# One Trainium2 core, two transformer blocks and a two-layer recurrent and block-attention model: reordering of the opening, of DVE's queue in the first attention, of the up granules and of the close

## The chip, the cores and the metric

The kernel runs on one core of one Trainium2 chip, as one program. The metric is the device time of an execution in microseconds (us). Each engine of the core has its own queue, worked off in order: TensorE (PE) multiplies, VectorE (DVE) and ScalarE (ACT) do elementwise work, GpSimd (POOL) some of it and transfers, SyncE (SP) issues the loads. They are held together by semaphores alone.

## The reference, cut to what matters

x has 256 rows of 1024 values in float32. The first model is one layer, the second two layers:

```
hn = rmsnorm(x);  proj = hn @ w_in                      # 3816 columns
o_a = sparse attention: scores of an index branch choose the 64 largest keys of a row, 8 heads
o_b = latent attention, 8 heads
h = x + (sigmoid(g_a) * (o_a @ w_branch_a) + sigmoid(g_b) * (o_b @ w_branch_b)) @ w_out
u = causal_conv3(rmsnorm(h) @ w_up);  h += (silu(gate) * val) @ w_down    # 2 x 2816 columns
h = rmsnorm(h)
h += hgrn2(rms_norm(h)); h += swiglu(rms_norm(h))       # 2 x 2816 columns
h += moba(rms_norm(h));  h += swiglu(rms_norm(h))
out = rms_norm(h)
```

## The kernel before, in words

All weights pass through a ring of three places in granules of up to 128 x 2048 values (up to 1 MB). SP loads granule n into `raw` as soon as `lo_ready` says that granule n - 3 has been split. ACT rounds it to `w_hi` (`hi(n)`, L548; it also needs `products_done` of granule n - 3), DVE subtracts to get `w_lo` (`lo(n)`, L1112), and PE multiplies three times: high operand by high weights, high by low, low by high. The operands are kept in the same two parts, `x_hi` and `x_lo` (together `x_both`), and `hid_hi` and `hid_lo`. So the order in which the program writes the calls of an engine is the order of its work, and each list (`act`, `dve`, `pe`, `pool`, `sp`) is written out by hand.

**Opening.** PE warms up with matmuls that nobody reads (`keep_busy`, L1980), turns x (`turn_x`, L1985), then does `first_product` (L2031 high, L2036 low) on granules 0 and 1 while ACT (L644 to L650) and DVE (L1216 to L1222) still make the operands. Granule 0 comes in two transfers of 256 rows. POOL first issues `pos_i` and `table`, then does two powers (`inverse_rms(0)`), then issues three more transfers.

**First attention.** Sixteen units u (0 to 7 latent, 8 to 15 sparse), in pairs. Per unit: PE scores, DVE `maxima` (L1369), ACT `exps` (L582), DVE `probs` (L1379, L1385), PE turns the probabilities (L2175), ACT copies them, PE takes the values (L2221). Between them PE does half granules of gate and branch products (`filler`), ACT their `hi`, DVE their `lo` (in `hidden1`), and DVE also the choice of the keys: eight times `largest` (L1334, L1337), then `choose_keys` (L1341 to L1343). `gate_branch_b` (L1428) and `gate_branch_a` (L1502, L1505) free banks and make the operand of w_out. `bounds` prepares constants for a later stage.

**The three feed-forward blocks** (`ffn0`, `ffn1`, `ffn2`; f = 0, 1, 2). Eleven pairs p of 256 gate and 256 value columns. A pair has two up granules, A (`half` 0, banks 0 and 1) and B (`half` 1, banks 2 and 3), and one down granule D. Up granules are taken by `feature_both`: a high part (L1929: 16 matmuls of 512 columns, `x_both` against `w_hi`; needs `hi_ready`) and a low part (L1934: 16 of 256 columns, `x_hi` against `w_lo`; needs `lo_ready`), then `products_done`. PE's order from pair 2 on: up(2), down(1), up(3), down(2), ... up(8), down(7), up(9), up(10), down(8), down(9), down(10). Pairs 2 to 7 run in a hardware loop of three turns by two. `up(p)` waits, before the high part into a half's banks, for `up_taken` of pair p - 1 and the same half; `down(p)` waits for `hlo_ready`, the hidden low part.

What ACT and DVE do for a pair is `post` and `after_down`. In ffn0, ACT: `take(p, 0)` (L826, waits for the products of A), `post_hi(p - 1)` (L860), `hi`, `conv_start(p, 0)` (L838), `take(p, 1)` (waits for B), `hi`, `conv_start(p, 1)`, then `hi`, `silu(p)` (L852). DVE: `take(p, 0)` (L1529, behind ACT's), `post_lo(p - 1)` (L1567), `lo`, `conv_taps(p, 0)` (L1541), `take(p, 1)`, `lo`, `conv_taps(p, 1)`, then `lo`, `hidden(p)` (L1561). In ffn1 and ffn2 there are no taps: `take(p, 0)`, `lo`, `take(p, 1)`, `lo`, `hidden(p)`, `post_lo(p)`. None of these lists is touched by the change.

**Close.** The last down granule is multiplied tile by tile (`by_tile`): (t, c) is a half of 128 rows and a half of 512 columns, each in its bank. DVE adds each tile to h (`add_last`, L1824), ACT squares it (L1094, L1096), DVE makes the variance (L1828, L1830), POOL the power, DVE and ACT scale, and the four quarters are stored.

## Time and profile before

| | us |
|---|---|
| time, median of 3 runs (lowest to highest) | 995.26 (995.1 to 996.19) |
| the profiled execution | 994.3 |
| its span, which the trace covers | 992.5 |
| busy in it: PE, weight loads (PEld), DVE, ACT, POOL | 979.6, 849.0, 668.9, 543.9, 42.9 |

All times below are of the one profiled execution, in us from the start of its span. Matmuls are pipelined: a matmul's shown length is its own, and the next starts before it ends, so a group of n is read by the distance of the starts. A row of the timeline has start, length, engine, line, operation, output and inputs, shapes, count, and in brackets how long the engine stood idle ahead of it and who released it.

### The profile page before, as it was taken

The page shows a single profiled execution, that of the slowest core. Times are in us where ns is not written, and L with a number is a line of the kernel's source. Part 1 is how long each engine was busy: PE and PEld are TensorE (multiplying, and loading weights), DVE is VectorE, ACT ScalarE, POOL GpSimd, SP SyncE. Part 2 cuts the span into 40 slices and gives each one's busy share as a digit, 9 for nine tenths or more (in the row PEclk, how much of TensorE's full clock was granted, in tenths as well). Part 3 has the DMA queues.
Part 4 walks back from the last instruction along what each step waited for, and adds up shares of the span by engine and source line. Part 5 has one row for each costly group of instructions (what it writes and reads, how often), then busy time and mean ns, then how long its engine had stood idle before and what let it go on. Part 6 is the DMA issues. An engine that isn't in the chain of part 4 may idle for free.

```text
span 992.5 us, 15723 instructions
## 1 busy us (share of the span) xinstructions
PE 979.6 (99%) x6364; PEld 849.0 (86%) x6364; DVE 668.9 (67%) x880; ACT 543.9 (55%) x707; POOL 42.9 (4%) x68
## 2 busy tenths in 40 slices
PE   9999999999999999999999999999999999999997
PEld 8887777898888888887889888888899898888886
DVE  5688877688777787777667565656645566555564
ACT  6777763476565665735455545454555555444452
POOL 1210000000000005000000000000000000000000
PEclk9999999999999999999999999999999999999999
DMA  9353435466555545754437656565553446656541
GB/s 308 102 195 124 134 130 191 150 221 216 198 186 195 182 158 179 250 157 144 143 114 258 203 193 203 193 199 188 191 170 127 166 132 216 207 173 208 172 167 43
DMA packets 121427, 175.89 MB, mean 177 GB/s; under 512 B 3183, under 2 KB 89786, under 8 KB 121370
## 3 DMA queue, kind: packets, MB, share of 16 engines
q1 hardware_dynamic: 119004, 168.82, 51.9%
q0 software_dynamic: 1600, 5.09, 1.7%
q10 hardware_dynamic: 766, 1.16, 0.5%
q8 instruction: 42, 0.69, 0.3%
q14 instruction: 15, 0.12, 0.0%
HBM read 173.82 MB, written 1.25 MB: 176 GB/s over the span
## 4 chain that ended last, share of the span: by engine, by line
PE 70%; issue 19%; DVE 6%; ACT 2%; DMA 1%; POOL 1%; SPq 0%; POOLq 0%; DVEq 0%; ACTq 0%
PE ps L1882 19%; PE ps L1929 16%; PE ps L1903 10%; PE ps L1934 8%; PE ps L1919 5%; PE ps L1947 3%; DVE w_lo L1112 2%; PE ps L1955 2%; DMA raw<-in_w_in 1%; PE ps L2388 1%; PE ps L1998 1%; ACT work L582 1%; PE ps L2449 1%; PE ps L2031 1%; ACT w_hi L548 1%
## 5 line engine op out<-in xcount | busy, mean ns | idle before, releaser
L1112 DVE TENSOR_TENSOR w_lo<-raw,w_hi 128x2048 fp32r<-128x2048 f32 (+3 forms) x160 | 361.4, 2262 | 125.3 <-ACT w_hi L548 124.9
L548 ACT ACTIVATE w_hi<-raw 128x2048 fp32r<-128x2048 f32 (+3 forms) x161 | 302.6, 1881 | 64.3 <-PE ps L1882 44.9
L1929 PE MATMUL ps<-x_both,w_hi 128*128 128x512 f32 x992 | 236.0, 390 | 0.0
L1929 PEld LDWEIGHTS ps<-x_both,w_hi 128*128 128x128 f32 x992 | 183.8, 188 | 36.6
L1934 PEld LDWEIGHTS ps<-x_both,w_lo 128*128 128x128 f32 x992 | 127.2, 191 | 4.8
L1934 PE MATMUL ps<-x_both,w_lo 128*128 128x256 f32 x992 | 128.7, 283 | 0.0
L826 ACT ACTIVATE work<-ps 128x512 f32<-128x512 f32 x66 | 39.4, 596 | 148.3 <-PE ps L1934 132.5
L1882 PE MATMUL ps<-w_hi,x_both 128*128 128x512 f32 (+1 forms) x320 | 100.0, 386 | 0.2 <-DVE w_lo L1112 0.2
L1882 PE MATMUL ps<-w_hi,hid_hi 128*128 128x512 f32 x240 | 93.9, 391 | 0.4 <-DVE work L1428 0.4
L1882 PE MATMUL ps<-w_lo,hid_hi 128*128 128x512 f32 x240 | 93.7, 390 | 0.0
L1882 PE MATMUL ps<-w_hi,hid_lo 128*128 128x512 f32 x240 | 93.4, 389 | 0.0
L1529 DVE TENSOR_TENSOR work<-ps,work 128x512 f32<-128x512 f32 x66 | 45.5, 689 | 61.5 <-ACT work L826 61.2
L1903 PE MATMUL ps<-w_hi,x_both 128*128 128x512 f32 x256 | 84.3, 398 | 0.2 <-DVE w_lo L1112 0.2
L1882 PEld LDWEIGHTS ps<-w_hi,x_both 128*128 128x128 f32 x320 | 59.2, 188 | 13.9 <-issue 2.7
L1882 PE MATMUL ps<-w_lo,x_both 128*128 128x512 f32 (+1 forms) x160 | 60.6, 379 | 0.0
L860 ACT ACTIVATE hid_hi<-work 128x512 fp32r<-128x512 f32 x33 | 20.8, 632 | 68.9 <-DVE work L1561 62.7
L1903 PEld LDWEIGHTS ps<-w_hi,x_both 128*128 128x128 f32 x256 | 48.1, 188 | 10.4 <-DVE w_lo L1112 0.4
L1882 PEld LDWEIGHTS ps<-w_hi,hid_hi 128*128 128x128 f32 x240 | 45.2, 188 | 9.5 <-DVE work L1428 0.7
L1882 PEld LDWEIGHTS ps<-w_hi,hid_lo 128*128 128x128 f32 x240 | 45.1, 188 | 9.6
L1882 PEld LDWEIGHTS ps<-w_lo,hid_hi 128*128 128x128 f32 x240 | 45.2, 188 | 8.3
L1947 PE MATMUL ps<-x_both,w_hi 128*128 128x256 f32 x384 | 49.4, 284 | 1.5 <-DVE x_both L1131 1.5
L1903 PE MATMUL ps<-w_lo,x_both 128*128 128x512 f32 x128 | 49.9, 390 | 0.0
(288 smaller groups left out, 1194.2 us busy)
## 6 DMA issues: line engine op xcount, KB each, us to landing
raw<-in_ffn_w SPq DMA_DIRECT2D x66, 1024.0 KB, 5.1
raw<-in_w_up SPq DMA_DIRECT2D x22, 1024.0 KB, 5.1
raw<-in_hgrn_w_in SPq DMA_DIRECT2D x16, 1024.0 KB, 5.4
raw<-in_w_in SPq DMA_DIRECT2D x12, 1024.0 KB, 5.7
raw<-in_moba_w_in SPq DMA_DIRECT2D x12, 1024.0 KB, 5.2
raw<-in_w_down SPq DMA_DIRECT2D x11, 1024.0 KB, 4.9
raw<-in_w_out SPq DMA_DIRECT2D x4, 1024.0 KB, 5.3
raw<-in_hgrn_w_out SPq DMA_DIRECT2D x4, 1024.0 KB, 6.2
```

The costliest lines, as they stand in the source:

```text
L548: act.activation(w_hi[:, n % RING, 0:kc * cols], raw[:, n % RING, 0:kc * cols], ACT.Copy).then_inc(s["hi_ready"], 1)
L826: act.activation(up[:, p % 2, 2 * half:2 * half + 2, :], src[:, :, S:2 * S], ACT.Copy).then_inc(s["up_half"], 1)
L860: act.activation(hid_hi[:, 2 * par:2 * par + 2, :].rearrange("p a b -> p (a b)"), hid[:, par, :], ACT.Copy).then_inc(s["hhi_ready"], 1)
L1112: dve.tensor_tensor(w_lo[:, n % RING, sl], raw[:, n % RING, sl], f32(w_hi[:, n % RING, sl]), ALU.subtract).then_inc(s["lo_ready"], 1)
L1529: dve.tensor_tensor(v, src[:, :, 0:S], v, ALU.add).then_inc(s["up_taken"], 1)
L1882: ins = pe.matmul(ps[:, bank + 2 * c + t, 0:n_c], x[:, chunks + kk, P * t:P * t + P], w[:, n % RING, w0:w0 + n_c], start=(first and kk == ...
L1903: ins = pe.matmul(ps[:, bank + 2 * c + t, :], x[:, chunks + kk, P * t:P * t + P], w[:, n % RING, w0:w0 + 512], start=(first and kk == 0 an ...
L1919: ins = pe.matmul(ps[:, bank, S * f:S * f + S], w[:, n % RING, 256 * k + P * f:256 * k + P * f + P], x[:, k, :], start=(k == 0 and q == 0) ...
L1929: pe.matmul(out, w_hi[:, n % RING, 256 * k + P * f:256 * k + P * f + P], x_both[:, k, :, :], start=(k == 0), stop=False)
L1934: ins = pe.matmul(ps[:, bank + f, 0:S], w_lo[:, n % RING, 256 * k + P * f:256 * k + P * f + P], x_hi[:, k, :], start=False, stop=(k == DC ...
L1947: pe.matmul(out[:, :, at_t], w_hi[:, n % RING, 256 * k + P * f:256 * k + P * f + P], x_both[:, k, :, at_t], start=(k == 0 and t == 0), sto ...
L1955: ins = pe.matmul(ps[:, banks[f], 0:S], w_lo[:, n % RING, 256 * k + P * f:256 * k + P * f + P], x_hi[:, k, :], start=False, stop=(k == DC ...
```

## The change

Opening: granule 0's first transfer is split into two of 128 rows; PE turns x before the four filler matmuls, not after; ACT makes an operand pair first and converts granules 0 and 1 in pieces; PE takes `first_product` block by block; POOL's five transfers are issued after the third granule has arrived and ahead of its powers. First attention: one `largest` moves from ahead of `lo(g0)` to behind `probs(1)`, two operations of `choose_keys` become one, `bounds(12)` and `lo(ba + 1)` move up. The blocks: `up` does both high parts, then both low parts. Close: the down tile (1, 1) is closed in the granule before, and the last granule's share goes by two pieces of 256 columns into banks 0 and 1; adds, squares and the variance follow.

```diff
-sp.dma_start(dst[:, 0:2, :], first[:, 0:2, c0:c0 + cols]).then_inc(s["first_in"], 16)
+for k in range(2):
+    sp.dma_start(dst[:, k, :], first[:, k, c0:c0 + cols]).then_inc(s["second_in" if k else "first_in"], 16)
 sp.dma_start(dst[:, 2:4, :], first[:, 2:4, c0:c0 + cols]).then_inc(raw_in[0], 16)
...
-pool.dma_start(pos_i[:, :], a["positions"][0].rearrange("(t p) -> p t", p=P), allow_slow_non_contiguous=True).then_inc(s["pos_in"], 16)
-pool.dma_start(table[0:NBUCKET, :], a["rel_bias_table_2"]).then_inc(s["table_in"], 16)
-
-pool.wait_ge(s["setup"], 2)
...
-inverse_rms(0)
-pool.wait_ge(s["hi_ready"], 1)
+pool.wait_ge(raw_in[2], 16)
+pool.dma_start(pos_i[:, :], a["positions"][0].rearrange("(t p) -> p t", p=P), allow_slow_non_contiguous=True).then_inc(s["pos_in"], 16)
+pool.wait_ge(s["setup"], 2)
+pool.dma_start(table[0:NBUCKET, :], a["rel_bias_table_2"]).then_inc(s["table_in"], 16)
 pool.dma_start(const[:, K_BUCKET:K_END], a["const"][:, K_BUCKET:K_END]).then_inc(s["shapes_in"], 16)
 pool.dma_start(posrow_i, a["positions"][0].partition_broadcast(P)).then_inc(s["posrow_in"], 16)
 pool.dma_start(g_ik, a["idx_k_norm_g"][0].partition_broadcast(P)).then_inc(s["gain_in"], 16)
+inverse_rms(0)
...
-first_cols = 2 * granules[0][5]
-act.wait_ge(s["first_in"], 16)
-act.activation(w_hi[:, 0, 0:first_cols], raw[:, 0, 0:first_cols], ACT.Copy).then_inc(s["first_hi"], 1)
+first_cols = granules[0][5]
+
+def first_piece(n, k0, k1, ready, count, signal):
+    act.wait_ge(ready, count)
+    piece = slice(first_cols * k0, first_cols * k1)
+    act.activation(w_hi[:, n, piece], raw[:, n, piece], ACT.Copy).then_inc(signal, 1)
+
 first_operand_hi(2, 4)
-act.wait_ge(raw_in[0], 16)
-act.activation(w_hi[:, 0, first_cols:2 * first_cols], raw[:, 0, first_cols:2 * first_cols], ACT.Copy).then_inc(s["hi_ready"], 1)
-first_operand_hi(4, 8)
-hi_of(1, 2)
+first_piece(0, 0, 1, s["first_in"], 16, s["first_hi"])
+first_piece(0, 1, 2, s["second_in"], 16, s["first_hi"])
+first_operand_hi(4, 6)
+first_piece(0, 2, 3, raw_in[0], 16, s["first_hi"])
+first_piece(0, 3, 4, raw_in[0], 16, s["hi_ready"])
+first_operand_hi(6, 8)
+first_piece(1, 0, 2, raw_in[1], 16, s["first_hi"])
+first_piece(1, 2, 4, raw_in[1], 16, s["hi_ready"])
+hi(2)
...
-    act.wait_ge(s["last_added"], 2 * t + 1)
+    act.wait_ge(s["last_added"], 2 * t + 2)
     act.activation(xn[:, t, 0:512], h[:, t, 0:512], ACT.Square, accum_out=ssq_half[:, t:t + 1]).then_inc(s["half_ready"], 1)
-    act.wait_ge(s["last_added"], 2 * t + 2)
-    act.activation(xn[:, t, 512:D], h[:, t, 512:D], ACT.Square, accum_out=ssq[:, 16 + t:17 + t]).then_inc(s["ssq_ready"], 1)
+    act.wait_ge(s["last_added"], 2 * t + 3)
+    if t == 1:
+        act.activation(xn[:, 1, 512:768], h[:, 1, 512:768], ACT.Square, accum_out=ssq_third).then_inc(s["half_ready"], 1)
+        act.wait_ge(s["last_added"], 6)
+        act.activation(xn[:, 1, 768:D], h[:, 1, 768:D], ACT.Square, accum_out=ssq[:, 17:18]).then_inc(s["ssq_ready"], 1)
+    else:
+        act.activation(xn[:, 0, 512:D], h[:, 0, 512:D], ACT.Square, accum_out=ssq[:, 16:17]).then_inc(s["ssq_ready"], 1)
...
-def first_lo(half, ready):
+def first_lo(half, ready, count):
     sl = slice(first_cols * half, first_cols * half + first_cols)
-    dve.wait_ge(ready, 1)
+    dve.wait_ge(ready, count)
...
 first_operand_lo(0, 4)
-first_lo(0, s["first_hi"])
-first_lo(1, s["hi_ready"]).then_inc(s["lo_ready"], 1)
+first_lo(0, s["first_hi"], 2)
+first_lo(1, s["hi_ready"], 1).then_inc(s["lo_ready"], 1)
...
 def choose_keys():
-    then(dve.tensor_scalar(isc, isc, -2.0e38, None, ALU.is_le))
-    then(dve.tensor_tensor(isc, isc, see, ALU.mult))
+    then(dve.scalar_tensor_tensor(isc, isc, -2.0e38, see, ALU.is_le, ALU.mult))
...
 lo(12)
-largest()
...
         largest()
         probs(0)
         probs(1)
+        largest()
...
-        if u == 12:
+        if u == 10:
             bounds(12)
...
         lo(ba)
+        lo(ba + 1)
...
-lo(ba + 1)
 gate_branch_b(1)
...
-def add_last(t, c):
-    if (t, c) == (1, 1):
+def add_last(t, c, part=None):
+
+    if (t, c) == (1, 1) and part is None:
+        dve.wait_ge(s["products_done"], G["end"] - 1)
+    elif part == 1:
         dve.wait_ge(s["products_done"], G["end"])
     else:
         dve.wait_ge(s["part_done"], 2 * t + c + 11)
-    hv = h[:, t, 512 * c:512 * c + 512]
-    dve.tensor_tensor(hv, ps[:, 4 + 2 * c + t, :], hv, ALU.add).then_inc(s["last_added"], 1)
-
-def last_variance(t):
+    v0 = 512 * c + 256 * (part or 0)
+    hv = h[:, t, v0:v0 + (512 if part is None else 256)]
+    sums = ps[:, 4 + 2 * c + t, :] if part is None else ps[:, part, 0:256]
+    dve.tensor_tensor(hv, sums, hv, ALU.add).then_inc(s["last_added"], 1)
+
+def half_variances(t):
     dve.wait_ge(s["half_ready"], HALVES[8] + t + 1)
...
+
+def last_variance(t):
...
 def scale_by_gain(t):
-    dve.wait_ge(s["last_added"], 2 * t + 1)
+    dve.wait_ge(s["last_added"], (2, 4)[t])
...
 dve.wait_ge(s["final2_in"], 16)
+add_last(1, 1)
 add_last(0, 0)
 add_last(0, 1)
 scale_by_gain(0)
+half_variances(0)
 add_last(1, 0)
 last_variance(0)
 scale_by_gain(1)
-add_last(1, 1)
+dve.wait_ge(s["last_added"], 1)
+add_last(1, 1, 0)
+half_variances(1)
+add_last(1, 1, 1)
+dve.wait_ge(s["half_ready"], HALVES[8] + 3)
+then(dve.scalar_tensor_tensor(var_half[:, 1:2], ssq_third, 1.0 / D, var_half[:, 1:2], ALU.mult, ALU.add))
 finish(0)
 last_variance(1)
 finish(1)
...
-        order = [(kk, t, c) for t in range(TT) for c in range(wide) for kk in ks]
+        order = [(kk, t, c, 0, 512) for t in range(TT) for c in range(wide) for kk in ks if (t, c) != (1, 1)]
+        order += [(kk, 1, 1, 256 * v, 256) for v in range(2) for kk in ks]
     else:
-        order = [(kk, t, c) for kk in ks for t in range(TT) for c in range(wide)]
-    for kk, t, c in order:
+        order = [(kk, t, c, 0, min(512, cols - 512 * c)) for kk in ks for t in range(TT) for c in range(wide)]
+    for kk, t, c, v0, n_c in order:
...
-        w0 = kk * cols + 512 * c
-        n_c = min(512, cols - 512 * c)
+        w0 = kk * cols + 512 * c + v0
         for q, (x, w) in enumerate(ops):
-            ins = pe.matmul(ps[:, bank + 2 * c + t, 0:n_c], x[:, chunks + kk, P * t:P * t + P],
+            ins = pe.matmul(ps[:, v0 // 256 if by_tile and (t, c) == (1, 1) else bank + 2 * c + t, 0:n_c], x[:, chunks + kk, P * t:P * t + P],
...
-                            start=(first and kk == 0 and q == 0), stop=(last and kk == kc - 1 and q == 2))
-        if by_tile and kk == kc - 1 and (t, c) != (TT - 1, wide - 1):
+                            start=((first or (by_tile and (t, c) == (1, 1))) and kk == 0 and q == 0), stop=((last or (closes and (t, c) == (1, 1))) and kk == kc - 1 and q == 2))
+        if by_tile and kk == kc - 1 and (t, c, v0) != (TT - 1, wide - 1, 256):
             ins.then_inc(s["part_done"], 1)
...
+def joined_high(n, bank, i=None):
     pe.wait_ge(s["hi_ready"], (n + 1) if i is None else 6 * i + (n + 1))
...
             pe.matmul(out, w_hi[:, n % RING, 256 * k + P * f:256 * k + P * f + P], x_both[:, k, :, :],
                       start=(k == 0), stop=False)
+
+def joined_low(n, bank, i=None):
+
     split_ready(n, i)
...
             ins = pe.matmul(ps[:, bank + f, 0:S], w_lo[:, n % RING, 256 * k + P * f:256 * k + P * f + P], x_hi[:, k, :],
                             start=False, stop=(k == DC - 1))
     ins.then_inc(s["products_done"], 1)
+
+def feature_both(n, bank, i=None):
+    joined_high(n, bank, i)
+    joined_low(n, bank, i)
...
-keep_busy(7, 4, ident)
 turn_x(0)
 pe.wait_ge(s["mix_in"], 16)
 pe.transpose(ps[:, 4, 0:8], vrow[0:8, 0, :], ident[0:8, 0:8]).then_inc(s["vrow_T"], 1)
 turn_x(1)
-keep_busy(7, 2, ident)
+keep_busy(7, 4, ident)
...
     _, _, _, kc, _, cols = granules[n]
-    for k0 in (0, 2):
-        if n == 0 and k0 == 0:
-            pe.wait_ge(s["first_hi"], 1)
-        else:
+    for k in range(kc):
+        if n == 0 and k < 3:
+            pe.wait_ge(s["first_hi"], k + 1)
+        elif n == 1 and k == 0:
+            pe.wait_ge(s["first_hi"], 4)
+        elif k >= 2:
             pe.wait_ge(s["hi_ready"], n + 1)
         for x in (x_hi, x_lo):
-            for k in (k0, k0 + 1):
-                first_ready(chunks + k, x is x_lo)
-                for t in range(TT):
-                    pe.matmul(ps[:, 4 + t, 0:cols], x[:, chunks + k, P * t:P * t + P], w_hi[:, n % RING, cols * k:cols * k + cols],
-                              start=(n == 0 and k == 0 and x is x_hi), stop=False)
+            first_ready(chunks + k, x is x_lo)
+            for t in range(TT):
+                pe.matmul(ps[:, 4 + t, 0:cols], x[:, chunks + k, P * t:P * t + P], w_hi[:, n % RING, cols * k:cols * k + cols],
+                          start=(n == 0 and k == 0 and x is x_hi), stop=False)
...
         for half in range(2):
             if p >= 1:
                 pe.wait_ge(s["up_taken"], twice + 2 * (PAIRS * f + p - 1) + half + 1)
-            feature_both(n + half, 2 * half, i)
-
-    def down(p, n, i=None, last=False):
+            joined_high(n + half, 2 * half, i)
+        for half in range(2):
+            joined_low(n + half, 2 * half, i)
+
+    def down(p, n, i=None, last=False, closes=False):
         first = 3 + PAIRS * f + p + 1
         pe.wait_ge(s["hlo_ready"], first if i is None else 2 * i + first)
-        token_product(n, 2 * (p % 2), 4, p == 0, last, hid_parts, i=i, by_tile=last)
+        token_product(n, 2 * (p % 2), 4, p == 0, last, hid_parts, i=i, by_tile=last, closes=closes)
     def first_down_high_first(n):
         for x, w in ((hid_hi, w_hi), (hid_hi, w_lo), (hid_lo, w_hi)):
...
     up(10, n0 + 28)
     down(8, n0 + 30)
     if f == 2:
-        down(9, n0 + 31)
+        down(9, n0 + 31, closes=True)
         down(10, n0 + 32, last=True)
         return
     down_tile(9, n0 + 31, 0)
```

## Rows read from the trace of the kernel before

**Rows 1.** The page's first part: busy time, share of the span, instructions.

```profile
PE 979.6 (99%) x6364; PEld 849.0 (86%) x6364; DVE 668.9 (67%) x880; ACT 543.9 (55%) x707; POOL 42.9 (4%) x68
```

**Rows 2.** Timeline of the opening: start, length, operation, count, idle time before.

```profile
5.07 1.77 PE L1980 MATMUL ps<-const 128*128 128x128 f32 x8
6.68 1.04 PE L1985 MATMUL ps<-const,h 128*128 128x128 f32 x8
...
8.47 1.02 ACT L644 ACTIVATE w_hi<-raw 128x976 fp32r<-128x976 f32 x1 [0.38 <-DMA raw<-in_w_in]
...
8.73 0.61 PE L1980 MATMUL ps<-const 128*128 128x128 f32 x4
...
9.54 3.83 PE L2031 MATMUL ps<-w_hi,x_both 128*128 128x488 f32 x16 [0.20 <-ACT w_hi L644]
```

**Rows 3.** Transfers from 0 to 20: count, size, median us to landing.

```profile
h<-in_x SPq DMA_DIRECT2D x2, 512.0 KB, 4.3
raw<-in_w_in SPq DMA_DIRECT2D x2, 488.0 KB, 7.0
```

**Rows 4.** Waits of PE over the span: us in total, times, longest.

```profile
PE ps L2175 <- DVE work L1385: 1.2, 2, 0.7
...
PE ps L1882 <- DVE work L1428: 0.4, 1, 0.4
...
PE ps L1998 <- DVE xn L1505: 0.4, 1, 0.4
```

**Rows 5.** Timeline of the first attention, DVE and ACT.

```profile
72.63 0.75 DVE L1334 MAX8 stat<-work 128x8 f32<-128x256 f32 x2
...
111.03 0.43 DVE L1341 TENSOR_SCALAR work<-work 128x512 f32<-128x512 f32 x1
...
151.94 0.29 DVE L1433 TENSOR_TENSOR x_both<-ps,x_both 128x128 fp32r<-128x128 f32 x1 [3.54 <-ACT x_both L765]
...
75.08 1.28 ACT L582 ACT_TABLE_LOAD   x1
...
81.04 1.91 ACT L548 ACTIVATE w_hi<-raw 128x2048 fp32r<-128x2048 f32 x1
```

**Rows 6.** The chain that ended last, within ffn1: start, length, operation.

```profile
540.44 3.63 PE ps L1929 x16
544.07 1.91 PE ps L1934 x16
545.98 3.65 PE ps L1929 x16
...
551.55 5.47 PE ps L1882 x24
```

**Rows 7.** Timeline of one turn of ffn0's loop.

```profile
273.38 0.60 ACT L826 ACTIVATE work<-ps 128x512 f32<-128x512 f32 x1 [3.10 <-PE ps L1934]
...
274.62 0.68 DVE L1567 TENSOR_TENSOR hid_lo<-work,hid_hi 128x512 fp32r<-128x512 f32 x1
...
278.75 0.40 PE L1882 MATMUL ps<-w_hi,hid_hi 128*128 128x512 f32 x1
```

**Rows 8.** Timeline of the end of ffn0.

```profile
339.47 3.82 PE L1929 MATMUL ps<-x_both,w_hi 128*128 128x512 f32 x16
...
346.55 0.68 DVE L1529 TENSOR_TENSOR work<-ps,work 128x512 f32<-128x512 f32 x1
...
352.99 0.68 DVE L1529 TENSOR_TENSOR work<-ps,work 128x512 f32<-128x512 f32 x1
...
366.16 0.76 PEld L2321 LDWEIGHTS ps<-w_lo,hid_hi 128*128 128x128 f32 x4 [0.24 <-DVE w_lo L1112]
```

**Rows 9.** Timeline of the end of ffn2.

```profile
955.48 2.29 DVE L1112 TENSOR_TENSOR w_lo<-raw,w_hi 128x2048 fp32r<-128x2048 f32 x1 [1.11 <-ACT w_hi L548]
```

**Rows 10.** Timeline of the close.

```profile
986.19 0.69 DVE L1824 TENSOR_TENSOR h<-ps,h 128x512 f32<-128x512 f32 x1
...
987.74 0.16 DVE L1830 SCALAR_TENSOR_TENSOR stat<-stat 128x1 f32<-128x1 f32 x1
```

More of the change, by code:

```diff
@@ L295, in build @@
         pos_col = stat[:, 158:160]
+        ssq_third = stat[:, 104:105]
         ssq_half, var_half = stat[:, 160:178], stat[:, 178:196]
@@ L300, in build @@
         table = sb("table", [NBUCKET + 1, HEADS])
-        names = """small_in mix_in first_in first_hi first_lo gate_scale first_x taps_in pos_in posrow_in const_in shapes_in gain_in table_in masks_in final_in final2_in bias_out bias_in out_done
+        names = """small_in mix_in first_in second_in first_hi first_lo gate_scale first_x taps_in pos_in posrow_in const_in shapes_in gain_in table_in masks_in final_in final2_in bias_out bias_in out_done
             setup blank warmed vrow_T vcol_done taps_T taps_done bias_ps bias_sb trig_ready
@@ L1861, in split_ready, with token_product @@
                 pe.wait_ge(s["lo_ready"], (n + 1) if i is None else 6 * i + (n + 1))
-            def token_product(n, chunks, bank, first, last, ops=parts, i=None, ready=None, part=None, by_tile=False):
+            def token_product(n, chunks, bank, first, last, ops=parts, i=None, ready=None, part=None, by_tile=False, closes=False):
                 if part != 1:
@@ L1921, in feature_product @@
                 ins.then_inc(s["products_done"], 1)
-            def feature_both(n, bank, i=None):
+            def joined_high(n, bank, i=None):
                 pe.wait_ge(s["hi_ready"], (n + 1) if i is None else 6 * i + (n + 1))
```

## The prediction

> **What bounds the kernel now.** I read the page first: TensorE (PE) is busy for 99% of the span [rows 1]. Then the waits of PE, to see what its queue still waits for: they sum to about 6 us, and three of them lie in the first attention [rows 4]. In the feed-forward blocks (ffn0, ffn1, ffn2) there are none. So the end moves in two ways only: a wait of PE disappears, or a new one appears where an edit removes cover. All that follows goes by PE's starts against what DVE and ACT finish, read in the timeline.
>
> **Opening.** Now PE does four filler matmuls (5.07) ahead of the turns of x (6.68), though x was issued at 0.76 and 1.2 and lands 4.3 us later in the median [rows 2, 3]. In the change the turns come first and the filler behind them. That moves the turns up by up to 1.6 us; they are ready at about 7.6, the four fillers (8 records at the later pace) fill to 8.7. The first weights: the two transfers of 488 KB land 6.72 and about 7.3 us after issue, at 8.38 and 9.4, so 488 KB take some 1.0 us and a block of 128 rows half of it: the first block lands near 7.9. ACT now does two operand pieces ahead of the first weights (0.7 us, from about 7.3), then 0.5 us for a block (half of row 8.47). The first product can start at 8.7 instead of 9.54: 0.8 us. The last quarter of high and with it DVE's low part follow ACT's smaller pieces and come a little earlier too. Taken: −1.0. Bounds: if the turns gain nothing, ACT's new order puts two operand pieces (0.8 us) ahead of the weights and the start is 0.3 later, +0.3; at best −1.5. POOL's five issues now stand behind the arrival of the third granule and ahead of POOL's first two powers, on whose results ACT's first copies of the projection wait; the issues end near 18 us and the variances for the powers come at 19, so those lose nothing. The table of shapes, which sat behind the powers, is issued sooner. No cost; if the powers slip, up to 1 us, for which ACT and DVE have PE's next products as cover. The gain reaches the attention since until there ACT and DVE follow PE.
>
> **First attention.** (a) PE waits 0.73 for the first probabilities [rows 4]. One `largest` (72.63, 1.7 us with its replacement up to the next split) leaves the chain ahead of them. The row maxima come 1.7 earlier, but ACT's load of its exponential table ends only at 76.36 [rows 5], so the exponentials gain 1.0, enough to end the wait: −0.9 with the restart. The moved `largest` falls behind both probabilities, where DVE would only wait for PE's next scores. (b) Behind it DVE and ACT run a chain of their own to the shorter wait for probabilities, 0.48. It starts from PE's scores (−0.9) but also from ACT's conversion at 81.04 (1.91), which PE's product sets as before and which lets it move by 0.6 only. The fused `choose_keys` takes away the tensor_scalar from 111.03 to the next start at 111.49, 0.46. The chain is 1.06 earlier, PE 0.9: another −0.15. (c) `bounds(12)`, four short operations of 0.84 us together, ends where `gate_branch_b(0)` starts, for which PE waits 0.4; moved two units up it lies in idle time of DVE: −0.4. (d) `lo(ba + 1)` moves into the 3.54 us in which DVE waits before 151.94 [rows 5]; the gating behind it comes 1.5 us sooner and PE's wait of 0.4 for `row_ready` goes: −0.4. Next late in all four is PE itself. Sum −1.9; between −1.0, if (a) only hands its wait on to (b), and −2.3.
>
> **The pairs, what they save.** The order A high, A low, B high, B low, D (down) becomes A high, B high, A low, B low, D. A high part of 16 matmuls takes 3.63 us behind another wide group and 3.65 behind a low part of 1.91 [rows 6]: one such seam fewer, 0.02 us, in each of nine pairs in each block: −0.5. The seams of a whole cycle come to 0.04 at most, so no more than −1.1, and 0 at least. The Trainium skill, TensorE: Matmul & The Clock Gate, section Back-to-back issue gap, has an isolated matmul cost its columns at 2.4 GHz plus 2.5 ns, whatever stands before it; by that the order is free and the sum is 0.5 higher. The row decides.
>
> **The pairs, loop of ffn0.** Nothing in DVE's and ACT's queues is reordered there, but the sum of A's banks (`take(p, 0)`) waits for A's low part, which now ends one high part (3.63 us) later against D. In ffn0 the hidden low part of the previous pair (`post_lo(p - 1)`) is queued behind `take(p, 0)`, and D waits for it. Now: take on ACT at 273.38, `post_lo` on DVE 274.62 to 275.30, D at 278.75: cover 3.45 [rows 7]. The delay of 3.63 exceeds it by 0.18; DVE to PE adds 0.06 to 0.15, and the first matmul of a restarted queue 0.1 more than its usual 0.23. Taken 0.35 for each of the seven D behind such a pair (D 1 to 7): +2.4; bounds 0.18 and 0.45, +1.3 to +3.2. The other waits keep cover: conversions of A' are due 5 us after they end, DVE still idles about 2 us in a cycle. In ffn1 and ffn2 `post_lo(p)` is a cycle early and nothing waits.
>
> **The pairs, end of ffn0.** Pairs 9 and 10 follow each other without D. B high of pair 10 now comes directly behind A high, and needs `take(9, 1)`. That add stands in DVE's queue behind take, post_lo, a split and the taps (344.84) and starts at 346.55, that is 7.1 us after A low ended (339.47), and ends at 7.8. PE wants the bank 1.92 + 3.63 = 5.55 after that: it waits 2.3. DVE's further chain is the one that PE meets at the end: split of the last granule, for which its weight load waits already 0.24 at 366.16 [rows 8]. Followed through: A low of pair 9 ends at 343.1 instead of 339.5; take(9,1) 350.2 for 346.55; split and taps to 354.85; silu, hidden and, behind A low of 10 at 356.6, take(10,0) at 357.4 instead of 352.99. From there each step keeps its distance to the last split, and all that follows is PE's. So +4.4, which contains the 2.3. Bounds: DVE's idle moments from 351 to 366 are 2.3 in sum, so if all are used up +2.1; with restarts +4.6.
>
> **The same place in ffn1 and ffn2.** No taps stand there. The split at 955.48 ends 4.93 us after A low (952.84), take(9,1) 0.65 behind it: 5.6 against PE's 5.55 [rows 9]. +0.1 each: +0.2 (0 to 0.5).
>
> **Close.** The last tile becomes two of 256 columns. The last add and square shrink by 0.25 and 0.2. But DVE must put `half_variances(1)`, the wait for the third sum and its add between, and `finish(0)` (0.66) still stands ahead of `last_variance(1)`. Now add 986.19, variance 987.74 [rows 10]. Then: add 0 at 986.1, half variance 986.45, add 1 at 986.65, third 987.1, finish 987.3, variance 987.95: +0.2 (−0.5, if ACT's smaller squares set the end, to +0.4).
>
> **Sum.** −1.0 − 1.9 − 0.5 + 2.4 + 4.4 + 0.2 + 0.2 = +3.8 us. The profiled execution took 994.3 (span 992.5, 1.8 around it), so 998.1 there. The median shown is 995.26, 0.96 more; on it 999.1.
>
> **Rivals.** (1) *The pairs' waits do not come*: ACT and DVE deliver in time. It would need `post_lo` to end within 1.91 us of A's low part, where the rows have 2.12, and take(9,1) within 5.55, where they have 7.8; the queues in the code speak against it. Then −1.0 − 1.9 − 0.5 + 0.2: 992.1. This is the one on the faster side, and it decides once both waits are below the cover. 0.07. (2) *The tail is absorbed*: no stall in the loop and DVE uses its idle moments, −3.4 + 2.1 + 0.4: 994.4. For it: the overshoot in the loop is only 0.18. Against: take(10,0) and the steps behind it depend on each other. 0.10. (3) *Only the tail*: loop stalls within the signals' slack, −3.4 + 4.4 + 0.4 = +1.4: 996.7. 0.10. (4) *A slow opening*: the filler at 5.07 runs 8 records in 1.77 us, the one at 8.73 runs 4 in 0.61, so PE's pace rose in between, though the page's clock row reads full for both. If PE idles between the two turns of x and the rise comes after the first product, its 16 matmuls take up to twice 3.8: +3 for −1.0, 1003. The Trainium skill, TensorE: Matmul & The Clock Gate, section What's actually happening, says that the array's clock is throttled by default and activity releases it; by that too the moved filler matters. 0.06. (5) Forecast, 0.67.
>
> **Numbers.** A measurement of this kernel can tell about 0.2%, 2 us, from no change: slower is above 997.25, faster below 993.27. Slower 0.67 + 0.06 = 0.73; same 0.20 (2 and 3); faster 0.07. The forecast's own bounds are about ±2.3; the range takes in (3) and leaves out (1), (2) and most of (4), about 0.2: 996.3 to 1001.3.
>
> **What would show it.** In the waits of PE: seven short ones for `hid_lo` (L1567's add) in ffn0 and none in ffn1 and ffn2; one of about 2.3 us for the add of L1529 near the end of ffn0; the last split there some 7 us later against the block's start. None left for L1385, L1428 and L1505 save some 0.4 at unit 9; the first w_in product near 8.7. Wrong it would be if the loop's cycle in ffn0 stays at 3.63 + 1.91 + 3.65 + 1.91 + 5.47 = 16.57 us, if the take at its end waits less, or if the opening starts later than 9.54.

## The result, and the profile after

Before 995.18 us (median of 6 runs, 994.93 to 996.75), after 1001.05 us (6 runs, 998.67 to 1001.29): ratio 1.0055 [1.0045, 1.0065], slower by 5.9 us. The forecast was 999.1, slower, with a range of 996.3 to 1001.3. The profiled execution of after took 1000.97 us (span 999.1); that of before 994.3 (span 992.5), so the traces differ by 6.6.

The waits of PE over the whole span of after (total, times, longest; compare [rows 4]):

```profile
PE ps L1957 <- DVE work L1543: 2.1, 1, 2.1
...
PE ps L1910 <- DVE hid_lo L1581: 1.0, 6, 0.2
PE ps L2358 <- DVE w_lo L1127: 0.8, 1, 0.8
PE ps L2425 <- issue: 0.7, 1, 0.7
PE ps L2033 <- DVE xn L1168: 0.6, 2, 0.5
PE ps L1931 <- DVE w_lo L1127: 0.5, 1, 0.5
PE ps L2210 <- DVE work L1398: 0.4, 1, 0.4
```

The waits of the first attention are gone but for 0.4 at unit 9; five new kinds stand in the feed-forward blocks. Set side by side, PE's starts give the account. Opening: the first product is 0.49 earlier, and 0.7 at 63 us. First attention: 2.4 more, 3.06 at the start of ffn0. Then the loop of ffn0 takes 2.7 back, its end 6.1 and the border behind ffn1 about 0.5.

The opening in the timeline of after (start, length; compare [rows 2]):

```profile
5.07 1.74 PE L2020 MATMUL ps<-const,h 128*128 128x128 f32 x8
...
6.90 1.09 PE L2020 MATMUL ps<-const,h 128*128 128x128 f32 x8
...
8.39 1.11 ACT L648 ACTIVATE w_hi<-raw 128x488 fp32r<-128x488 f32 x2
...
9.05 1.15 PE L2066 MATMUL ps<-w_hi,x_both 128*128 128x488 f32 x4 [0.16 <-ACT w_hi L648]
```

Eight turns at 5.07 take 1.74, eight at 6.90 take 1.09: PE's pace rises in between, as it did in before.

A turn of ffn0's loop in after (compare [rows 7]):

```profile
275.18 0.60 ACT L836 ACTIVATE work<-ps 128x512 f32<-128x512 f32 x1 [4.67 <-PE ps L1965]
...
276.42 0.68 DVE L1581 TENSOR_TENSOR hid_lo<-work,hid_hi 128x512 fp32r<-128x512 f32 x1
...
277.23 0.49 PE L1910 MATMUL ps<-w_hi,hid_hi 128*128 128x512 f32 x1 [0.17 <-DVE hid_lo L1581]
```

The add of the hidden low part ends at 277.10, behind PE's last low matmul. D starts every 17.00 us (260.23, 277.23, then 294.21), against 16.57 before. Seven D wait, as forecast: six for 0.17 us, which are the six of the list, and D(7) for 0.10, which the list leaves out.

The end of ffn0: DVE, then PE (compare [rows 8]), then a table by stretch of after (columns: stretch, its length, busy us and count of PE, PEld, DVE, ACT, POOL; PE's granted clock; DMA share; GB/s):

```profile
348.21 1.78 DVE L1555 SCALAR_TENSOR_TENSOR work<-work,vcol 128x254 f32<-128x254 f32 x4
349.92 0.68 DVE L1543 TENSOR_TENSOR work<-ps,work 128x512 f32<-128x512 f32 x1
...
350.65 5.54 PE L1957 MATMUL ps<-x_both,w_hi 128*128 128x512 f32 x16 [2.06 <-DVE work L1543]
```

```profile
348.00:350.00 2.00, 0.59 (x3) 0.17 (x1) 1.96 (x6) 1.24 (x1) 0.00 (x0) 1.00 0.39 47
350.00:351.00 1.00, 0.35 (x2) 0.30 (x3) 1.00 (x2) 0.37 (x1) 0.00 (x0) 1.00 0.74 303
351.00:352.00 1.00, 1.00 (x4) 0.81 (x3) 1.00 (x1) 0.73 (x2) 0.00 (x0) 0.63 1.00 414
352.00:353.00 1.00, 1.00 (x4) 0.75 (x3) 1.00 (x2) 0.00 (x0) 0.00 (x0) 0.50 0.65 254
353.00:354.00 1.00, 1.00 (x4) 0.81 (x3) 0.96 (x3) 0.00 (x0) 0.00 (x0) 0.50 0.07 23
354.00:355.00 1.00, 1.00 (x4) 0.76 (x4) 0.50 (x2) 0.47 (x1) 0.00 (x0) 0.67 0.79 172
355.00:356.00 1.00, 1.00 (x6) 0.82 (x5) 0.69 (x1) 0.16 (x1) 0.00 (x0) 1.00 1.05 357
```

PE waits 2.06 us for take(9,1), as forecast. Not forecast is what comes next: the granted clock falls to 0.50 (1.2 of 2.4 GHz), with 4 matmuls in a microsecond where 355:356 has 6. From B high's start at 350.65 to the first low matmul at 356.04 it takes 5.39 us instead of 3.65 [rows 6]: 1.74 us more. Five of the six runs of after show a granted clock of 0.996 or 0.997 over the span; the sixth, with 0.999, took 998.67 us, 2.4 less than the median.

### The profile page after: what moved, and what is told of

Its sections match the earlier page's. It is cut to its first block, busy times and chain, and to the rows that moved or that the text cites. A ratio compares the mean times of both kernels' runs of the same rounds, so it can differ in the third digit from the quotient of the medians.

```text
span 999.1 us, 15741 instructions
## 1 busy us (share of the span) xinstructions
PE 982.5 (98%) x6366; PEld 850.2 (85%) x6366; DVE 665.2 (67%) x882; ACT 541.9 (54%) x712; POOL 42.3 (4%) x68
## 4 chain that ended last, share of the span: by engine, by line
PE 71%; issue 20%; DVE 5%; ACT 3%; POOL 1%; DMA 1%; POOLq 0%; DVEq 0%; ACTq 0%
PE ps L1910 19%; PE ps L1957 16%; PE ps L1931 10%; PE ps L1965 8%; PE ps L1947 5%; PE ps L1982 3%; PE ps L1990 2%; DVE w_lo L1127 2%; ACT w_hi L549 1%; PE ps L2425 1%; PE ps L2033 1%; ACT work L583 1%; PE ps L2486 1%; PE ps L2066 1%; PE ps L2210 1%
## 5 line engine op out<-in xcount | busy, mean ns | idle before, releaser
L549 ACT ACTIVATE w_hi<-raw 128x2048 fp32r<-128x2048 f32 (+1 forms) x160 | 300.5, 1880 | 51.2 <-PE ps L1910 30.8
L1957 PE MATMUL ps<-x_both,w_hi 128*128 128x512 f32 x992 | 233.1, 392 | 2.1 <-DVE work L1543 2.1
L1957 PEld LDWEIGHTS ps<-x_both,w_hi 128*128 128x128 f32 x992 | 186.4, 189 | 41.5 <-DVE work L1543 3.0
L1965 PEld LDWEIGHTS ps<-x_both,w_lo 128*128 128x128 f32 x992 | 123.6, 192 | 2.7
L1965 PE MATMUL ps<-x_both,w_lo 128*128 128x256 f32 x992 | 124.4, 283 | 0.0
L1910 PE MATMUL ps<-w_hi,hid_hi 128*128 128x512 f32 (+1 forms) x242 | 95.0, 393 | 1.1 <-DVE hid_lo L1581 1.0
L1910 PE MATMUL ps<-w_lo,hid_hi 128*128 128x512 f32 (+1 forms) x242 | 94.0, 388 | 0.0
L1910 PE MATMUL ps<-w_hi,hid_lo 128*128 128x512 f32 (+1 forms) x242 | 93.8, 388 | 0.0
L1931 PE MATMUL ps<-w_hi,x_both 128*128 128x512 f32 x256 | 84.3, 398 | 0.1
L1931 PEld LDWEIGHTS ps<-w_hi,x_both 128*128 128x128 f32 x256 | 48.1, 188 | 10.3 <-DVE w_lo L1127 0.4
L1931 PE MATMUL ps<-w_lo,x_both 128*128 128x512 f32 x128 | 49.9, 390 | 0.0
```

The source lines that it names most:

```text
L549: act.activation(w_hi[:, n % RING, 0:kc * cols], raw[:, n % RING, 0:kc * cols], ACT.Copy).then_inc(s["hi_ready"], 1)
L1910: ins = pe.matmul(ps[:, v0 // 256 if by_tile and (t, c) == (1, 1) else bank + 2 * c + t, 0:n_c], x[:, chunks + kk, P * t:P * t + P], w[:, ...
L1931: ins = pe.matmul(ps[:, bank + 2 * c + t, :], x[:, chunks + kk, P * t:P * t + P], w[:, n % RING, w0:w0 + 512], start=(first and kk == 0 an ...
L1957: pe.matmul(out, w_hi[:, n % RING, 256 * k + P * f:256 * k + P * f + P], x_both[:, k, :, :], start=(k == 0), stop=False)
L1965: ins = pe.matmul(ps[:, bank + f, 0:S], w_lo[:, n % RING, 256 * k + P * f:256 * k + P * f + P], x_hi[:, k, :], start=False, stop=(k == DC ...
```

## Experiments

The theory after reading the trace: pair order costs 8.8 us in three parts (loop, end of ffn0 with a clock fall caused by PE's idle stretch, border of ffn1), each made by DVE work that stands behind a take; everything else gains 3. All kernels were timed in rounds against before (5 to 11 runs of each), whose medians were 994.76 (runs 1 to 4), 994.77 (5 to 8) and 994.92 (9 to 12). Stretches are given from D to D, the starts of the down products: before, D(0) to D(7) of ffn0, seven turns, is 116.11 us. "Behind D(8)" is the stretch from D(8) to PE's last group of ffn0 (16.32 before).

**1. Pair order undone.**

```diff
                     for half in range(2):
...
-                        joined_high(n + half, 2 * half, i)
-                    for half in range(2):
-                        joined_low(n + half, 2 * half, i)
+                        feature_both(n + half, 2 * half, i)
```

> The changed kernel with the up granules of all three feed-forward blocks in the old order (high A, low A, high B, low B); opening, first attention and close as changed. Theory: the three other parts are worth what the trace of after shows, -3.06 us at the start of ffn0, and +0.15 at the close, and the pairs cost the rest, +8.8 (loop of ffn0 +2.7, its end +6.1 with 1.7 of it from the granted clock, borders of ffn1 and ffn2 +0.45, seams -0.4): 995.2 - 3.06 + 0.15 = 992.3 us, ratio to before 0.997. Rival: the 3 us won ahead of ffn0 are lost again behind it, on transfers that set the pace later, which the trace of after can't show because it is late for other reasons: 994.3 to 995.2, ratio 0.999 to 1.000.

Measured 990.98, ratio 0.9960 [0.9946, 0.9973]: the other edits gain 3.8 us by the medians, 2.4 by the spans (990.1 against 992.5). The rival fell: no transfer takes the gain back. But the profiled execution loses 1.5 us at one place in the HGRN layer:

```profile
463.03 0.88 PE L2423 MATMUL ps<-work 128*32 128x32 f32 x43
465.83 0.51 PE L2423 MATMUL ps<-work 128*32 128x32 f32 x21 [1.92 <-issue]
```

PE stops inside a run of small matmuls and waits for nothing that the profile shows. This wait is 0.4 in before, 0.7 in after and between 0.4 and 1.9 in the other traces. A 0.02 MB transfer on the queue of kind "instruction" lies in the stretch 463:467. In all 14 traces such a transfer begins 2.25 to 2.52 us before PE goes on, however long the stop was; so the end of the stop goes with it. No run varied it, so that it is the cause isn't shown.

**2. Pair order alone**, on the kernel before (the same edit, the other way round).

> The kernel before with only the order of the up granules changed (high A, high B, low A, low B in all pairs of the three blocks). Theory: +8.8 us whatever came earlier, since waits and granted clock in ffn0 depend on nothing ahead of it: 995.2 + 8.8 = 1004.0, with a wait for DVE of some 2.06 us in pair 10 of ffn0 and a granted clock of 0.50 to 0.67 in the 4 us behind it. Rival (the prediction's sizes): the drop of the clock belongs to the combination, and the pairs alone cost 6.5 (loop 2.4, end 4.4, borders 0.2, seams -0.5): 1001.7.

1004.48, ratio 1.0089 [1.0075, 1.0103]: +9.7 us by the medians, +10.8 by the spans (1003.3 against 992.5). From D(0) to D(7) of ffn0 118.85 us (before 116.11, after 118.83), on to D(8) 31.74 (27.70, 31.73), on to PE's last group of ffn0 18.41 (16.32, 18.41). Every part has the size that it has in after, wait and clock fall included, so none depends on what came earlier. With ffn1 and ffn2, the pairs' parts sum to 9.3 in this trace and in after's, so 8.8 was 0.5 low. The rest of the 10.8 is 0.9 at the unexplained place of run 1 (1.3 us here) and 0.7 of a later first product (10.24).

**3. Does the idle stretch lower the clock?** Eight superfluous matmuls ahead of A high of pair 10, overwritten by it:

```diff
+                        if f == 0 and p == 10 and half == 0:
+                            pe.wait_ge(s["hi_ready"], n + 1)
+                            for k in range(DC):
+                                pe.matmul(ps[:, 0, :], w_hi[:, n % RING, 256 * k:256 * k + P], x_both[:, k, :, :],
+                                          start=(k == 0), stop=(k == DC - 1))
                         joined_high(n + half, 2 * half, i)
```

> The changed kernel with 8 more 512-column matmuls (w_hi by x_both of the same granule into the same bank, overwritten by the real pass right behind them) ahead of high A of pair 10 of ffn0. They take 8 x 0.227 = 1.82 us and end before DVE's take(9,1) lets high B go, so they cost nothing by themselves and leave 0.2 us of the 2.06 us wait. Theory: the granted clock fell because PE was idle for those 2 us: it stays at 1.00, high B takes 3.65 instead of 5.39 us, and the kernel is 1.7 us faster than after, 999.3. Rival: the clock falls for another reason: no change, 1001.05, with the same 0.50 to 0.67 behind the wait.

999.01, ratio 1.0039 [1.0025, 1.0053]. The timeline of this kernel:

```profile
346.37 3.79 PE L1957 MATMUL ps<-x_both,w_hi 128*128 128x512 f32 x16
350.41 3.93 PE L1957 MATMUL ps<-x_both,w_hi 128*128 128x512 f32 x16 [0.25 <-DVE work L1543]
354.18 4.00 PE L1965 MATMUL ps<-x_both,w_lo 128*128 128x256 f32 x32
```

B high starts no earlier against the loop, but takes 3.77 us, the granted clock stays at 1.00, and D(8) follows 30.14 us behind D(7) instead of 31.73. More work, 1.6 us less (2.0 by the medians): the idle stretch was the cause.

**4. Pair 10 of ffn0 in the old order**, all other pairs as changed.

```diff
                         joined_high(n + half, 2 * half, i)
+                        if f == 0 and p == 10:
+                            joined_low(n + half, 2 * half, i)
                     for half in range(2):
-                        joined_low(n + half, 2 * half, i)
+                        if not (f == 0 and p == 10):
+                            joined_low(n + half, 2 * half, i)
```

> The changed kernel, but pair 10 of ffn0 alone in the old order; all other pairs as changed. Low A (1.9 us) then runs while DVE gets to its take(9,1), so high B waits 0 to 0.2 us instead of 2.06, and DVE's take(10,0) comes 3.6 us earlier. Theory: the whole extra of the end of ffn0 goes (wait 2.06, clock 1.74, DVE's chain behind it about 2), and the loop's +2.7 stays: 1001.05 - 5.8 = 995.2 us; no granted clock under 1.00 between 345 and 375 us. Rival 1: the clock falls there also without the long wait: 997.0. Rival 2: the chain behind is set by DVE being late out of the loop, not by pair 10: only wait and clock go, 997.2.

997.88, ratio 1.003 [1.0021, 1.004]: rival 2. Wait and clock fall go (0.15 left; D(7) to D(8) 28.21 us), but the last splits of ffn0 stay late: the wait on L1931 for `w_lo` is now 1.0, that on L2361 0.8, and the stretch behind D(8) 18.97 us instead of 16.32. My theory had put that lateness on pair 10's take; it isn't there.

**5. Pairs 9 and 10 in the old order** (`p >= 9` in that edit).

> The changed kernel with pairs 9 and 10 of ffn0 in the old order (the run with pair 10 alone in the old order took 997.88 us and still had its last group of L2361 3.2 us later behind the start of down(7) than before). Theory: it is pair 9 in pair order that makes DVE late for the rest: its take(9,0) comes 3.6 us later, and post_lo(8), two splits and the taps of both halves queue behind it; with pair 9 in the old order the end of ffn0 takes the 44.0 us of before: 997.9 - 3.1 = 994.8. Rival: DVE is already late out of the loop (down(7) starts late by its wait for post_lo) and pair 9 changes nothing or little: 997 to 998.

994.55, ratio 0.9997 [0.9988, 1.0006]. D(7) to D(8) 27.81, behind it 16.28: the end of ffn0 is as before, and both waits for `w_lo` are gone. So take(9,0), 3.6 us later, makes DVE late: post_lo(8), two splits and both halves' taps queue behind it up to the last split of the block.

**6. The loop: hidden parts ahead of the take**, on ACT and DVE alike.

```diff
+                    if f == 0 and p >= 2:
+                        post_lo(p - 1, i)
                     take(p, 0, i)
                     if f == 0 and p == 1:
                         hidden(0)
-                    if f == 0 and p >= 1:
-                        post_lo(p - 1, i)
+                        post_lo(0, i)
```

> The changed kernel, but in the loop of ffn0 (pairs 2 to 9) ACT issues post_hi(p-1) and DVE post_lo(p-1) ahead of take(p,0) instead of behind it; both operands have been there since 3 us before. Theory: down(p-1) waited for hid_lo only because post_lo stood behind a take that in pair order comes 3.6 us later; the waits on L1910 for DVE go and the turn falls from 17.00 to 16.55 us (seven turns, 16.57 before less 0.02 of the seam), -2.9 us. In pair 9 DVE's take(9,1) comes about 0.6 us earlier too, and with it the end of ffn0: 1001.05 - 2.9 - 0.6 = 997.6. Rival 1: another wait (high A of the next pair on up_taken, or ACT's splits behind the take) fills the place: turns stay at 17.0, 1001. Rival 2: the shorter wait at pair 10 (1.4 instead of 2.06 us) also leaves the granted clock at 1.00: 995.9.

995.28, ratio 1.0006 [0.9997, 1.0015]. D(0) to D(7) takes 115.95 us: all waits of L1912 for `hid_lo` are gone, and the loop is 0.16 shorter than before. In the turn shown above, whose D starts at 274.78 here, the add of the hidden low part now starts 3.63 us ahead of D, where it was 0.81, and it stands ahead of the take:

```profile
271.15 0.69 DVE L1582 TENSOR_TENSOR hid_lo<-work,hid_hi 128x512 fp32r<-128x512 f32 x1 [0.70 <-ACT hid_hi L870]
...
273.69 0.69 DVE L1544 TENSOR_TENSOR work<-ps,work 128x512 f32<-128x512 f32 x1 [1.84 <-ACT work L836]
```

At pair 10 rival 2 held. PE, and its clock in the stretches around:

```profile
346.35 3.96 PE L1959 MATMUL ps<-x_both,w_hi 128*128 128x512 f32 x16 [1.54 <-DVE work L1544]
```

```profile
346.00:347.00 1.00, 0.65 (x3) 0.55 (x4) 1.00 (x2) 0.67 (x2) 0.00 (x0) 1.00 0.97 397
347.00:348.00 1.00, 1.00 (x6) 0.82 (x5) 1.00 (x1) 0.42 (x1) 0.00 (x0) 1.00 1.00 414
348.00:349.00 1.00, 1.00 (x6) 0.80 (x5) 1.00 (x3) 0.00 (x0) 0.00 (x0) 1.00 0.30 111
```

An idle stretch of 1.54 us left the clock at 1.00, where 2.06 lowered it. All eleven runs of this kernel have 0.998 or 0.999 over the span.

**7. Both together.**

> Both of the other two together: post_hi(p-1) and post_lo(p-1) ahead of take(p,0) in the loop of ffn0, and pairs 9 and 10 of ffn0 in the old order. Theory: the two costs are separate and add up, so pair order in ffn0 costs nothing: 994.8 - 2.9 = 991.9, or, from the run without pair order (990.98) plus the two borders of ffn1 and ffn2 (0.65 + 0.2) less 27 x 0.02 of seams, 991.3. Rival: they are one cost (DVE's queue is full and gives back at the end what it wins in the loop): 994 to 995.

991.84, ratio 0.9973 [0.9962, 0.9984]. Loop 115.94, then 27.71, then 16.58: the costs are separate and add up, but for 0.3 us behind D(8) (16.28 in run 5). Pair order in ffn0's loop is then free, and worth its seams.

**8. Pair order only in pairs 1 to 9 of ffn1 and ffn2** (the condition `f == 0 or p == 10`).

> The changed kernel with pair order only in pairs 1 to 9 of ffn1 and ffn2 (ffn0 and both pairs 10 in the old order). Theory: what is left is the change of shape between 512- and 256-column matmuls, one less per pair: 17 to 18 x 0.02 = -0.36 against the run with the old order everywhere (990.98): 990.6, and no wait on L2033 for DVE at the border of ffn1, since it comes from pair 10's late take. Rival: pair 9 alone makes the border late by 0.47 as in after: 991.1. The medians of two sets of runs may not tell these apart; the turns (16.55 against 16.57 us) and the waits in the profile do.

990.85, ratio 0.9961 [0.9947, 0.9974]; run 1 had 990.98. D(0) to D(7) takes 115.87 and 115.88 us in ffn1 and ffn2 against 116.01 in run 1: 0.02 a turn. The border of ffn1 (from D(8) to PE's last groups of the block) takes 14.88 us, 14.90 in before and 15.36 in after: the late steps there come from pair 10, as expected. The medians don't tell it from run 1; the traces do. The four kernels that follow build on this one.

**9. First attention undone** (all four edits), **10. the moved `largest` alone undone**. The part that both have:

```diff
             largest()
             g0 = G["gate"]
             lo(12)
+            largest()
             lo(g0)
...
                     probs(1)
-                    largest()
```

> The kernel with pair order only in pairs 1 to 9 of ffn1 and ffn2 (990.85 us), with the four edits of the first attention undone together (largest, fused choose_keys, bounds(12), lo(ba+1)). Theory: they are worth what the starts of PE showed between 63 us and ffn0, 2.3 us: 993.2, and the three waits for DVE come back (1.2 for probabilities in two, 0.4 for the gate, 0.4 for the turns). Rival: a part of it only came from the earlier opening, which leaves DVE and ACT more room: 0.5 to 1.5 us, 991.4 to 992.4.

> As the run before it, but only the moved `largest` goes back ahead of the split; fused choose_keys, bounds(12) and lo(ba+1) stay as changed. Theory: PE's wait of 0.7 us for the first probabilities comes back with its restart, +0.9: 991.75, and PE's later wait for unit 9 stays near 0.4. Rival: the moved `largest` only hands its wait on to unit 9 (the prediction's lower bound): then going back costs 0.9 at the first and gives 0.4 to 0.5 back at unit 9, 991.3. The profile tells the two apart, the medians hardly.

993.50, ratio 0.9983 [0.9974, 0.9992], and 991.73, ratio 0.9970 [0.9960, 0.9981]: 2.65 and 0.9 us more than run 8. From the first matmul of 512 columns on `hid_hi` ahead of the attention's units (at 57.79 in before; the first mark) to D(0) of ffn0 the traces have 154.50 and 152.91 us against 152.08, that is 2.4 and 0.8 more. The waits of PE in run 9, then the one in run 10:

```profile
PE ps L2211 <- DVE work L1400: 1.2, 2, 0.8
...
PE ps L1911 <- DVE work L1443: 0.4, 1, 0.4
PE ps L2034 <- DVE xn L1520: 0.4, 1, 0.4
```

```profile
PE ps L2210 <- DVE work L1399: 0.7, 1, 0.7
```

Run 10 has the first wait back (the turns of unit 0 are 0.95 later) but none at unit 9, where run 8 waits 0.4: of the 0.95 that the moved `largest` wins it hands 0.13 on.

**11. Opening undone**, on all engines; PE's and SP's part of it:

```diff
-            for k in range(2):
-                sp.dma_start(dst[:, k, :], first[:, k, c0:c0 + cols]).then_inc(s["second_in" if k else "first_in"], 16)
+            sp.dma_start(dst[:, 0:2, :], first[:, 0:2, c0:c0 + cols]).then_inc(s["first_in"], 16)
...
+            keep_busy(7, 4, ident)
             turn_x(0)
...
-            keep_busy(7, 4, ident)
+            keep_busy(7, 2, ident)
```

> As the two before, but with the opening of the kernel before (filler matmuls ahead of the turns of x, first weights in one transfer of 256 rows, POOL's issues first) and the first attention as changed. Theory: the opening is worth the 0.7 to 1.2 us that PE's starts showed at 57 us: first product at 9.5 again, 991.8. Rival 1: the attention's first chain is set by DVE and ACT from their own later work, so that a later opening is absorbed there: 991.0. Rival 2: it is POOL's later issues that let the first transfers land sooner, and the gain is larger with them, 1.5 us: 992.3.

992.59, ratio 0.9979 [0.9970, 0.9988]: 1.7 us more than run 8, nearest to rival 2 in size. Its trace shows where PE loses it:

```profile
7.60 1.09 PE L2011 MATMUL ps<-const,h 128*128 128x128 f32 x8 [0.74 <-DMA h<-in_x]
...
9.26 1.02 ACT L645 ACTIVATE w_hi<-raw 128x976 fp32r<-128x976 f32 x1 [2.18 <-DMA raw<-in_w_in]
...
10.33 0.48 PE L2057 MATMUL ps<-w_hi,x_both 128*128 128x488 f32 x1 [1.19 <-ACT w_hi L645]
```

PE waits for the second half of x, then ACT waits for one transfer of 488 KB and converts all 976 columns of it at once. Here ACT could start at 9.26, in before at 8.47 [rows 2]; PE follows at 10.33. With it the first product starts at 9.54, 10.24 and 10.33 in three traces; with the new one between 8.25 and 9.21 in eleven, 8.66 in the mean. The first 488 KB, one transfer or two, have landed at 8.38, 9.08 and 9.17 in the three, at 7.32 to 7.52 in the eleven. The next transfer, 488 KB in both openings, lands at 9.51 to 10.37 against 8.60 to 8.83. So not only the first block comes sooner, and rival 2 stands: POOL's later issues and the smaller blocks were undone together and not separated. The time from the first mark to D(0) is 152.33 us against 152.08 in run 8, so the attention absorbs nothing.

**12. Close undone.** The tile is again one bank of 512 columns with one last add.

```diff
-                    order = [(kk, t, c, 0, 512) for t in range(TT) for c in range(wide) for kk in ks if (t, c) != (1, 1)]
-                    order += [(kk, 1, 1, 256 * v, 256) for v in range(2) for kk in ks]
+                    order = [(kk, t, c) for t in range(TT) for c in range(wide) for kk in ks]
...
-            add_last(1, 1)
             add_last(0, 0)
...
-            add_last(1, 1, 0)
-            half_variances(1)
-            add_last(1, 1, 1)
+            add_last(1, 1)
```

> The kernel with pair order only in pairs 1 to 9 of ffn1 and ffn2 (990.85 us), with the close of the kernel before: last tile in one bank of 512 columns, one last add. Theory: the split close costs more small operations than it saves, 0.15 us: 990.7. This is the version that should be the fastest of all, with opening and first attention as changed, and 4.1 us under before. Rival (the split close does save): the last add 0.25 and the last square 0.2 shorter, 991.3. Only the profile, from the last down product to the end of the span, can tell these apart.

990.60, ratio 0.9961 [0.9947, 0.9974]: the lowest median of all, 4.3 us under before and 10 under after, though from run 8 (990.85) the medians don't tell it. From D(8) of ffn2 to the end of the span 22.95 us against 23.15 with the split close: 0.2. The add and the variance that answer [rows 10], in after:

```profile
992.58 0.42 DVE L1843 TENSOR_TENSOR h<-ps,h 128x256 f32<-128x256 f32 x1
992.92 0.15 DVE L1847 TENSOR_SCALAR stat<-stat 128x1 f32<-128x1 f32 x1
993.10 0.42 DVE L1843 TENSOR_TENSOR h<-ps,h 128x256 f32<-128x256 f32 x1
993.58 0.16 DVE L1877 SCALAR_TENSOR_TENSOR stat<-stat 128x1 f32<-128x1 f32 x1
993.77 0.75 DVE L1860 SCALAR_TENSOR_TENSOR h<-h,stat,g_final 128x512 f32<-128x512 f32 x1
994.44 0.15 DVE L1851 SCALAR_TENSOR_TENSOR stat<-stat 128x1 f32<-128x1 f32 x1
```

From the start of the last add that counts to the variance it took 1.55 before and takes 1.86 (992.58 to 994.44): two adds of 0.42 cost more than one of 0.69, and `finish(0)` still stands in the way. The forecast's own steps took 1.85 (986.1 to 987.95).

## Why the prediction was right, and where it was not

- **Opening, −1.0: right in place, short in size.** The turns came first, and PE starts at 8.66 in the mean of eleven traces (forecast 8.7). The one trace of before was an early one of its kind (9.54, others 10.24 and 10.33), so the gain is 1.4 by the means of these starts and 1.7 by the medians of run 11, beyond the forecast's best of 1.5. One size was off: the first 128 rows land at 6.54 to 6.90, not near 7.9. In all eleven traces ACT takes them 0.8 to 2.0 us later and without idling, so the start hangs on PE's turns and not on the weights; with the old opening ACT stood idle for them for 0.38, 0.90 and 2.18 us. A term that rests on when a transfer lands should have had the range for it.
- **First attention, −1.9: measured −2.25** (154.57 to 152.32 us between the marks, before and after), −2.4 by run 9. (a) and (b) together, to the turns of unit 10: 67.71 to 66.58 us behind the first mark, 1.13 against 1.05 forecast. (c) and (d) were 0.4 each and gave 0.5 and 0.6. Run 10 shows how the two overlap: without (a), the fused `choose_keys` alone is worth 0.5 at unit 10 (67.64 in run 9, 67.11 in run 10); the prediction's 0.15 is its share behind (a).
- **Seams, −0.5: right.** [Rows 6] had 3.63 and 3.65; the chain of after, in ffn1, has the groups joined:

```profile
557.58 5.47 PE ps L1910 x24
563.04 7.25 PE ps L1957 x32
570.30 3.83 PE ps L1965 x32
574.13 5.47 PE ps L1910 x24
```

  A turn is 16.55, not 16.57; over 7 turns 115.87 in ffn1 and 115.88 in ffn2 against 116.02 and 116.01 before. The row decided, as the prediction said, against the order that costs nothing by the price of an isolated matmul in the Trainium skill, TensorE: Matmul & The Clock Gate, section Back-to-back issue gap.
- **Loop of ffn0, +2.4: 2.7,** or 2.9 with the seams taken out; run 6 removes just this. The mechanism (post_lo behind take, cover 3.45 against a delay of 3.63) was right; 0.43 net a turn against 0.35 less a seam.
- **End of ffn0, +4.4: measured 6.1, the mis-sized term.** The wait (2.3 forecast, 2.06) and the chain behind it were right: 6.1 less the clock's 1.74 is 4.4, and run 3, without the fall, has 4.5 (30.14 and 18.41 against 27.70 and 16.32). Missing was PE's clock. The prediction asked what a faster or slower pace does to the opening only; it didn't ask what a pause of 2 us does to the matmuls behind it; in take(10,0)'s chain, which hangs on A low of pair 10, their delay came through in full. Runs 4 and 5 also correct my later reading: the chain hangs on take(9,0), as in the prediction's own steps, not on pair 10.
- **ffn1 and ffn2, +0.2: +0.7.** From D(7) to D(8) they take 0.12 and 0.13 more than before, as forecast. Not foreseen: take(10,0) comes 3.6 us later at the border of ffn1 too, split and adds follow it, and PE's turns wait 0.5 for `xn` (L2033 in the list above). "No taps stand there" was only half of the question; a border with adds and a norm stands there.
- **Close, +0.2: right** (from D(8) to the end 22.96 in before, 23.14 in after; 0.2 by run 12).
- The sum: the forecast's −1.0 −1.9 −0.5 +2.4 +4.4 +0.2 +0.2 = +3.8 against +5.9 by the medians. Two errors were opposed: opening and attention gained more, clock and border cost more. The result is inside the range by 0.25 us, and that is luck in part: with opening and attention at their forecast, 0.7 and 0.35 less, it would have been 1002.1, outside it. Rivals 1 to 3 fell with the waits; rival 4 with the first product at 9.05.

## What to carry to other kernels

Moving one step of the bounding engine later moves every result that another engine takes from it; ask of each such take what stands behind it in its queue, and move the independent work ahead of it first (run 6 made free what cost 2.9 us). Where the last rounds of a loop follow each other without the work that separates them inside it, cost them on their own: here they cost 6.1 of the 9.3 us. When a long idle stretch of PE can't be avoided, check the clock rows behind it; here filling it with matmuls that nobody reads won 1.6 us.
